# A hybrid decoder layer on 8 cores: the prompt sequence worked through in three parts instead of two halves

**Trace summary.** The page is one execution under the profiler, slowest core; times in us unless marked ns, Lnnn a source line. Parts: engine busy times, 40 slices in busy tenths (PEclk is TensorE's granted clock), DMA queues, the critical chain, the costliest instruction groups (busy, mean ns, idle before and its releaser), DMA issues.

```text
span 3665.3 us, 58078 instructions; the slowest of 8 cores (3643.1 to 3665.3 us)
## 1 busy us (share of the span) xinstructions
PE 3523.0 (96%) x22576; PEld 2154.0 (59%) x22708; DVE 1342.2 (37%) x2432; ACT 684.8 (19%) x1274; POOL 291.8 (8%) x559
## 2 busy tenths in 40 slices
PE   5999999999999999999999989888899999999999
PEld 3666666666666444444444465357466666666666
DVE  2434333333332334333333314355324343333333
ACT  2211000000464001100000332555530000000000
POOL 0100000010000101111110000000001000010000
PEclk9999999999999999999999999988799999999999
DMA  6755635353644775569683673543255435353535
GB/s 146 119 79 90 108 56 95 55 94 66 135 111 88 113 126 95 101 107 146 111 136 66 148 176 78 122 104 107 65 122 87 72 61 93 58 93 64 87 58 128
DMA packets 139817, 363.50 MB, mean 99 GB/s; under 512 B 38016, under 2 KB 66048, under 8 KB 116512
## 3 DMA queue, kind: packets, MB, share of 16 engines
q0 software_dynamic: 78912, 278.96, 46.4%
q1 hardware_dynamic: 60640, 80.82, 7.2%
HBM read 605.19 MB, written 33.46 MB: 174 GB/s over the span
## 4 chain that ended last, share of the span: by engine, by line
PE 92%; DMA 4%; issue 1%; ACT 1%; SPq 1%; DVE 1%; ACTq 0%; DVEq 0%; POOLq 0%
PE ps L625 51%; PE ps L651 24%; PE ps L1734 3%; PE ps L1326 3%; PE ps L939 2%; PE ps L528 2%; PE ps L1281 2%; PE ps L908 2%; DMA arena<-w1d 1%; DMA arena<-xpT 1%; PE ps L1301 1%; DMA o_wv<-arena 1%; PE ps L1575 1%; PE ps L1591 1%; PE ps L1601 1%
## 5 line engine op out<-in xcount | busy, mean ns | idle before, releaser
L625 PE MATMUL ps<-arena 128*128 128x347 bf16 (+2 forms) x11200 | 1857.4, 328 | 5.4 <-DVE arena L710 0.9
L625 PEld LDWEIGHTS ps<-arena 128*128 128x128 bf16 x11264 | 1100.5, 98 | 748.9 <-issue 2.6
L651 PE MATMUL ps<-arena 128*128 128x347 bf16 (+2 forms) x5596 | 946.2, 328 | 12.8 <-DMA arena<-w1d 7.1
L651 PEld LDWEIGHTS ps<-arena 128*128 128x128 bf16 x5632 | 549.0, 98 | 385.1 <-issue 15.1
L725 DVE SCALAR_TENSOR_TENSOR arena<-ps,arena 128x347 f32<-128x347 f32 (+2 forms) x768 | 432.0, 563 | 540.2 <-PE ps L651 538.9
L675 ACT ACTIVATE arena<-arena 128x347 f32<-128x347 f32 (+2 forms) x352 | 185.8, 528 | 2263.0 <-DVE arena L710 2262.8
L710 DVE TENSOR_TENSOR arena<-ps,arena 128x347 f32<-128x347 f32 (+2 forms) x352 | 198.0, 563 | 710.9 <-PE ps L625 698.8
L715 DVE TENSOR_TENSOR arena<-arena,ps 128x347 bf16<-128x347 f32 (+2 forms) x352 | 197.1, 560 | 288.8 <-PE ps L625 284.5
L712 DVE TENSOR_TENSOR arena<-arena 128x347 f32<-128x347 f32 (+2 forms) x352 | 198.4, 564 | 272.8 <-ACT arena L675 272.8
L542 ACT ACTIVATE arena<-arena 128x347 bf16<-128x347 f32 (+5 forms) x339 | 170.1, 524 | 227.0 <-DVE arena L1477 109.5
L528 PE MATMUL ps<-arena 128*128 128x347 bf16 (+3 forms) x324 | 109.2, 355 | 68.8 <-ACT arena L542 66.6
(11 more groups left out here) (169 smaller groups left out, 1366.2 us busy)
## 6 DMA issues: line engine op xcount, KB each, us to landing
arena<-w1gu POOLq DMA_DIRECT2D x88, 1024.0 KB, 10.0
arena<-w2gu POOLq DMA_DIRECT2D x44, 1024.0 KB, 8.3
arena<-win POOLq DMA_DIRECT2D x36, 1024.0 KB, 9.6
arena<-w1d POOLq DMA_DIRECT2D x128, 256.0 KB, 5.3
arena<-ctile POOLq DMA_DIRECT2D x80, 256.0 KB, 7.4
arena<-w2d POOLq DMA_DIRECT2D x64, 256.0 KB, 4.7
arena<-w1d POOLq DMA_DIRECT2D x64, 192.0 KB, 4.6
hscr<-arena SPq DMA_DIRECT2D x16, 520.0 KB, 4.1
```

Of the source, the lines that this page charges most:

```text
L625: m = e.matmul(ps[:, :n], lhsT=self.WP[q % 4][:, k * NCH + ko, :], rhs=XN[:, ko, t0:t0 + n], start=(ko == 0), stop=(ko == NCH - 1))
L651: m = e.matmul(ps[:, :n], lhsT=WD[d % 4][:, k, :], rhs=ACTB[:, k, t0:t0 + n], start=(k == 0), stop=(k == gn - 1))
```

**Old kernel.**

| what | value |
| --- | --- |
| median of 3 runs | 3658.35 us (3656.25 to 3854.41) |
| span of the profiled execution, slowest core | 3665.3 us (its fastest core 3643.1 us) |
| TensorE (PE) busy | 3523.0 us, 96% |
| VectorE (DVE) busy | 1342.2 us, 37% |
| ScalarE (ACT) busy | 684.8 us, 19% |
| DMA, mean share of 16 engines, rate | 0.46 + 0.07 + 0.004, 99 GB/s |
| HBM read | 605.19 MB, 174 GB/s over the span |
| chain of waits, share on PE | 92% |

**Reference program.**

```python
def _swiglu(x, wg, wu, wd):
    return (jax.nn.silu(x @ wg) * (x @ wu)) @ wd          # D 2048, D_FF 5632

h = x + 0.5 * _swiglu(_rms(x, g_ffn1), w1_gate, w1_up, w1_down)
z = _rms(h, g_mix) @ w_in                                 # width 4608
qa, ka, va, u, v, qm = jnp.split(z, IN_SPLITS, axis=-1)
oa = combine(dilated attention of qa, ka, va)             # (128,1), (512,4), (2048,16); 8 heads x 128
ob = _sgu_prompt(u, v, w_s, b_s)                          # chunks of 128 positions
om = _mem_attend(qm, mk, mv)                              # 256 memory tokens
h = h + concat(_rms(oa), _rms(ob), _rms(om)) @ w_out
y = h + 0.5 * _swiglu(_rms(h, g_ffn2), w2_gate, w2_up, w2_down)
```

**Patch.** The sequence is cut into parts of 640, 704 and 704 positions. Both cores of a pair run the first SwiGLU (P0, 656 columns) and the mixing block and output product over part one. The next pass (P1, 704 columns) differs by core: the core with index 0 in its pair runs the second SwiGLU over part one, with the second SwiGLU's weights behind the names `wxgu` and `wxd`; the other runs the first SwiGLU over part two, with the first one's. Its input is chosen with masks that are 1 or 0 by core (`mask_dve`, `sel_dve`, and the scale in `out_dve`). A middle stage makes keys and values of 704 positions from what the mask leaves: of part one again on the one core, of part two on the other. Then both cores run the first SwiGLU over the last 704 positions that they own (part two or three; P2), the mixing block, the output product and the second SwiGLU (P3, 720 columns with the sample tokens). All passes have 2 column tiles. The attention has 6 and then 8 items of scores per head, where it had 10; its accumulators are opened by a first matmul and no longer cleared by VectorE. The 80 cache tiles go half into P1 and half into P2.

The diff, cut to its core:

```diff
-TP = 1024
 TS = 16
-T = TP + TS
+NA, NB = 640, 704
+T = NB + TS
+CTX = 3 * NB
 EPS = 1e-6
 SCALE = 128 ** -0.5
 NEG = -30000.0
 N_BUCKETS = 32
 REL_MAX_DIST = 2048
 
-T3 = [(0, 347), (347, 347), (694, 346)]
-T2 = [(0, 512), (512, 512)]
+T1 = [(48, 328), (376, 328)]
+TA = [(64, 320), (384, 320)]
+TO = [(64, 288), (352, 352)]
+TB = [(0, 352), (352, 352)]
+TC = [(16, 352), (368, 352)]
+T4 = [(0, 360), (360, 360)]
+TILES = {"P0": T1, "P1": TB, "P2": TC, "P3": T4}
+NEXT = {"P0": "n1a", "P1": "n1x", "P2": "n1c", "P3": None}
+FIRST = {"P0": "n0a", "P1": "n0x", "P2": "n0c", "P3": "n2s"}
 FGROUPS = [(0, 6), (6, 6), (12, 8), (20, 8), (28, 8), (36, 8)]
...
-        for p, wgu in (("P0", self.w1gu), ("PK", None), ("P1", self.w1gu), ("X", None), ("O", None), ("P2", self.w2gu)):
-            if p == "PK":
-                for s in range(8):
-                    slab((p, s), self.win[4 + s])
-            elif p == "X":
-                for s in (8, 9, 10, 11, 14, 15, 12, 13, 16, 17, 4, 0, 5, 1, 6, 2, 7, 3):
-                    slab((p, s), self.win[s])
-            elif p == "O":
-                for s in range(8):
-                    slab((p, s), self.wout[s])
-            else:
-                pl = 0
-                for g0, gn in FGROUPS:
-                    for f in range(g0, g0 + gn):
-                        slab((p, f), wgu[f])
+        def ffn_slabs(p, wgu):
+            pl = 0
+            for g0, gn in FGROUPS:
+                for f in range(g0, g0 + gn):
+                    slab((p, f), wgu[f])
+                    self.step_slabs(p, pl, slab)
+                    pl += 1
+                for m in range(16):
+                    self.wd_of[p, g0, m] = self.n_wd
+                    self.n_wd += 1
+                    if m % 2:
                         self.step_slabs(p, pl, slab)
                         pl += 1
-                    for m in range(16):
-                        self.wd_of[p, g0, m] = self.n_wd
-                        self.n_wd += 1
-                        if m % 2:
-                            self.step_slabs(p, pl, slab)
-                            pl += 1
+
+        def mix_slabs(st):
+            for s in (8, 9, 10, 11, 14, 15, 12, 13, 16, 17, 4, 0, 5, 1, 6, 2, 7, 3):
+                slab(("X", st, s), self.win[s])
+            for s in range(8):
+                slab(("O", st, s), self.wout[s])
+
+        ffn_slabs("P0", self.w1gu)
+        mix_slabs(0)
+        ffn_slabs("P1", self.wxgu)
+        for s in (4, 5, 6, 7, 8, 9, 10, 11, 14, 15):
+            slab(("PK", s), self.win[s])
+        ffn_slabs("P2", self.w1gu)
+        mix_slabs(1)
+        ffn_slabs("P3", self.w2gu)
+
...
-        self.ffn_pe(e, "P0", T3, "n0P", "n1P", [5, 6, 7])
-        self.prev_pe(e)
-        self.ffn_pe(e, "P1", T2, "n0", "n1", [6, 7])
-        self.mix_pe(e)
-        self.attn_pe(e)
-        self.catnorm_pe(e)
-        self.out_pe(e)
-        self.ffn_pe(e, "P2", T3, "n2", None, [])
+        self.ffn_pe(e, "P0")
+        self.mix_pe(e, 0)
+        self.attn_pe(e, 0)
+        self.catnorm_pe(e, 0)
+        self.out_pe(e, 0)
+        self.ffn_pe(e, "P1")
+        self.mid_pe(e)
+        self.ffn_pe(e, "P2")
+        self.mix_pe(e, 1)
+        self.attn_pe(e, 1)
+        self.catnorm_pe(e, 1)
+        self.out_pe(e, 1)
+        self.ffn_pe(e, "P3")
 
...
+    def sel_dve(self, e, m, g0):
+
+        e.wait_ge(self.hm_in[m % 2], 16 * (m // 2 + 1))
+        for ti, (t0, n) in enumerate(TB):
+            k = 2 * m + ti
+            e.wait_ge(self.dve_freed, self.banks.freed["P1", "d", g0, m, ti])
+            if k >= 3:
+                e.wait_ge(self.sq_full, self.sq_no["n1x", (k - 3) // 2, (k - 3) % 2] + 1)
+            e.scalar_tensor_tensor(out=self.selb[k % 3][:, :n], in0=self.R[:, m, t0:t0 + n], scalar=self.cst[:, C_M1:C_M1 + 1],
+                                   in1=self.hmb[m % 2][:, t0:t0 + n], op0=ALU.mult, op1=ALU.add).then_inc(self.sel_set, 1)
 
...
+    def mask_dve(self, e, c):
+
+        e.wait_ge(self.xb_in[c % 3], 16 * (c // 3 + 1))
+        if c >= 3:
+            e.wait_ge(self.hm_out[c % 3], 32 * (c // 3))
+        for ti in range(2):
+            e.wait_ge(self.dve_freed, self.banks.freed["P0", "d", FGROUPS[LAST][0], c, ti])
+        m0 = self.cst[:, C_M0:C_M0 + 1]
+        e.tensor_scalar(out=self.hmo[c % 3], in0=self.R[:, c, 0:NB], scalar1=m0, scalar2=None, op0=ALU.mult)
+        e.scalar_tensor_tensor(out=self.xb[c % 3], in0=self.R[:, c, 0:NB], scalar=m0, in1=self.xb[c % 3], op0=ALU.mult, op1=ALU.add).then_inc(self.hm_set, 1)
+
...
+    def mask_sp(self, e, c):
+        e.wait_ge(self.hm_set, c + 1)
+        e.dma_start(out=self.hmsk[c], in_=self.hmo[c % 3]).then_inc(self.hm_out[c % 3], 16)
+        e.dma_start(out=self.hsel[c], in_=self.xb[c % 3]).then_inc(self.hm_out[c % 3], 16)
+        if c + 3 < NCH:
+            e.wait_ge(self.hm_out[c % 3], 32 * (c // 3 + 1))
+            e.dma_start(out=self.xb[c % 3], in_=self.xbT[c + 3]).then_inc(self.xb_in[c % 3], 16)
+
...
+                if st == 0:
+                    e.scalar_tensor_tensor(out=self.R[:, m, t0:t0 + n], in0=ps[:, :n], scalar=self.cst[:, C_M0:C_M0 + 1], in1=hb[:, t0:t0 + n],
+                                           op0=ALU.mult, op1=ALU.add).then_inc(self.dve_freed, 1)
+                else:
+                    e.tensor_tensor(out=self.R[:, m, t0:t0 + n], in0=ps[:, :n], in1=hb[:, t0:t0 + n], op=ALU.add).then_inc(self.dve_freed, 1)
...
+            "wxgu": w1gu if half else w2gu, "wxd": w1d if half else w2d,
```

More of the change, by code:

```diff
@@ L178, in layout @@
         self.RB = al([NCH, T], BF16)
+        act_off = al.off
+        self.ACTB = al([8, T], BF16)
+        wd_off = al.off
+        self.WD = [al([8, 128], BF16) for _ in range(4)]
         r_off = al.off
@@ L181, in layout @@
         free_off = al.off
[L184 to L194, removed]
+        self.XN = {"P0": self.RA, "P1": self.RA, "P2": self.RB, "P3": self.RB}
+        self.MX = (self.RA, self.RB)
+        self.CAT = (self.RB, self.RA)
+        al = at(b_off, act_off)
         self.memN = al([NCH, 256], BF16)
-        assert al.off <= r_off
         al = at(free_off)
@@ L281, in semaphores @@
         self.wd_in = [sem("wd_in%d" % i) for i in range(4)]
-        self.x_in = [sem("x_in%d" % i) for i in range(16)]
+        self.x_in = [sem("x_in%d" % i) for i in range(8)]
         self.sq_full, self.sq_used = sem("sq_full"), sem("sq_used")
@@ new lines, in tables @@
+        ffn_slabs("P0", self.w1gu)
[6 more added lines that the diff above has]
+        ffn_slabs("P3", self.w2gu)
+        self.vb_no, n = {}, 0
+        self.vo_no, out = {}, [0, 0]
+        self.vbo_no, bout = {}, [0, 0]
+        for st in range(2):
+            nb = (5, 6)[st]
+            for s in range(4):
+                for b in range(nb):
+                    n += 1
+                    self.vb_no[st, s, b] = n
+                for half in range(2):
+                    u = 2 * s + half
+                    parts = 2 if st and half else 1
+                    out[half] += 16 * parts
+                    bout[half] += 32 * parts
+                    self.vo_no[st, u], self.vbo_no[st, u] = out[half], bout[half]
@@ L638, in ffn_pe @@
             if gi == LAST and nxt is not None:
-                self.norm_begin_pe(e, nxt, tiles, stat_banks)
-                self.banks.use = [b for b in range(8) if b not in stat_banks]
+                self.norm_begin_pe(e, nxt, tiles)
             for ds in range(8):
@@ L689, in ffn_act, with ffn_dve @@
                 self.rst_act(e, nxt, ti, t0, n)
-    def ffn_dve(self, e, p, tiles, norm, which):
+    def ffn_dve(self, e, p):
+        tiles, norm = TILES[p], FIRST[p]
         nt = len(tiles)
         _, rst, _ = self.norm_of(norm)
+        if p == "P2":
+            for k in range(2):
+                e.wait_ge(self.nb_out[k], 64)
         pl = 0
@@ L1040, in tiles_pool @@
     def tiles_pool(self, e, p, pl):
-        while p == "P1" and self.n_tile < 80 and self.tile_place[self.n_tile] <= pl:
+        while self.n_tile < 80 and p in ("P1", "P2") and self.tile_place[self.n_tile] <= (p, pl):
             i = self.n_tile
             if i == 0:
-                for k in range(2):
-                    e.wait_ge(self.nb_out[k], 64)
-                    e.wait_ge(self.vb_out[k], 128)
-                e.wait_ge(self.kn_set, 24)
+                e.wait_ge(self.dve_freed, self.banks.freed["o", 0, 15, 1])
@@ new lines, in mix_dve, with k_out_no @@
+                e.wait_ge(self.rdm_set, 8 * st + k + 1)
+                e.wait_ge(self.psum_full, self.banks.full["mo", st, k])
+                e.tensor_tensor(out=CAT[:, 12 + h, t0:t0 + n], in0=self.bank_of(("mo", st, k))[:, :n], in1=self.rden[k % 2][:, :n], op=ALU.mult).then_inc(self.dve_freed, 1)
+    def k_out_no(self, st, i):
+        own = [j for j, it in enumerate(self.mix_items()) if it[0] == "K" and j % 6 == i % 6]
+        return 16 * (len(own) * st + sum(1 for j in own if j <= i))
@@ new lines, in mix_sp @@
+    def mix_sp(self, e, st):
```

(127 more changed lines are left out.)

1440 lines of the change are left out of this document (778 added, 662 removed).

**Outcome.** Slower: a run takes 3.7% more time than it did.

The changed kernel takes 3797.45 us (median of 4 runs, 3789.18 to 3853.27) against 3659.18 us before. The ratio is 1.0368, with a 95% interval of 1.0343 to 1.0392: 3.7% slower, or 135 us. The forecast was 3595 us. In the profiled execution the span went from 3665.3 to 3794.3 us, 129 us more. Comparisons of times leave disturbed executions out, which is why a ratio need not be that of two medians.

The account below looks back on a forecast made before the run. TensorE was taken to bound the kernel where the change acts. From 3658 us, 296 came off for fewer columns, 208 came back in the mixing and middle stages and 25 for boundary and weights: 3595 us, range 3530 to 3680.

Parts of the forecast that it names:

- Step 1: In the passes: columns fall from 3104 to 2784, tiles of 328 to 360 columns take 139 to 153 ns, removing 296 us.
- Step 2: In the passes: one more pass boundary, and weights that must come faster, give 25 us more.
- Step 3: In the projections: growth from 296 to about 450 us, with a start of its own, a mask and two stores.
- Step 4: Other stages: attention and norms from 178 to 230 us, output product 124 to 162, middle stage 138 to about 102.
- The strongest case against the forecast: Weight stream in the passes: a queue holding only some 95 GB/s, passes of 728 us, kernel about 3900 us; thought unlikely.

**Why the prediction was wrong.**

The forecast was 3595 us (3530 to 3680); the kernel took 3797 us. It was wrong in its direction too. Two terms of the sum failed. One more pass boundary and "weights that must come faster" were put at 25 us and cost 127 us. The projections were to grow by 154 us and grew by 236 us. Together that is 184 of the 202 us between forecast and time.

**The main cause of the measured outcome:** the smaller matmul tiles ask for the same weights in less time, four passes read them instead of three, and the transfers that choose the second pass's input (the masked copies that `mask_dve` and `mask_sp` make, and their reloads) were added in stages where others already waited for DMA. TensorE then waits, and is at half clock for a while behind the long waits. With these copies left out of the first mixing block and half of each gate-up slab loaded, the kernel was 0.34% faster than before (ratio 0.9966) and not 3.7% slower; with the reloads of the mask's input at the end of the second pass left out too, 0.9% faster (0.9907). These three together are 169 us of the changed kernel's 3797 us, more than the 135 us that it lost. The fewer matmul columns are a real gain and the second mixing block a real cost; with the three taken away they leave a gain of about 34 us, where the forecast said 63 us. These runs leave out work that the result needs: they price the transfers, and are no kernels to be used.

**Step 1, "the change removes 296 us" from the passes by fewer columns: the matmuls' sizes held, the stages did not.** Matmuls of 328, 352 and 360 columns ran at 139, 149.5 and 152.5 ns, as the line through the two old forms said. The busy time of the two matmul groups fell by 240 us (2803.6 to 2563.9 us) and not by 296, in part because some ran at half clock. TensorE's idle time in the passes rose from 33 to 113 us. The passes fell by 169 us, not by 271 us (296 less 25). The next step has the reason.

**Step 2, "weights that must come faster" and one more boundary for 25 us: the step that failed first.** It measured 127 us (296 less 169). The forecast took the rate that was needed, about 112 GB/s, beside a stage that had 116 GB/s at a DMA share of 0.68, and read the rest of the share as room. The passes in fact moved 110 to 150 GB/s at shares of 0.62 to 0.82, and with them the waits for weight tiles of the down projection came to 62 us, from about 9 us before. A mean share under 1 did not show whether a 192 or 256 KB tile, in one of four buffers and in one queue with 1 MB slabs, comes back within the 7 to 10 us that four of them last (four times 1.8 to 2.4 us). The median 256 KB tile still did (4.7 to 5.3 us from issue to landing before, 5.9 to 7.7 us after); the waits came from the late ones. Where six rows make a tile, the time from one request to the next fell from 2.65 to 1.8 us. With half of each gate-up slab loaded, the passes were 81 us shorter and these waits 18 us. With the masked copies and the reloads at the end of the second pass left out too, the four passes took 2620 us, 30 us above what the 296 us alone would give.

The strongest case against the forecast was in this place, but its mechanism was another, a queue that gives only 95 GB/s and a kernel of 3900 us. The queue of the weights moved 100 to 127 GB/s in the four passes, cache tiles and the next stage's slabs included, and the passes lasted 654 to 720 us, not 728 us each. The loss came from single late tiles.

**Step 3, the projections from 296 to 450 us: they took 532 us.** The second block's 237 us is its share of the 450 us by columns (236 us); the first block's 295 us is the miss. By columns alone 296 us would have become 389 us, so the forecast had about 61 us for the second start, the mask and the stores together. The masked copies stand in one queue with the stores of the values, whose buffers ScalarE needs, and TensorE waits for ScalarE: TensorE was idle 98 us in this stage, and 22 us with the copies left out, when the stage took 213 us. With 32 copies of the same size but nothing to wait for it took 272 us, and the 384 KB stores of values landed 20.6 us after their issue, 4.5 us without copies. With all waits and steps but mostly 64 of 704 columns it took 251 us. Both the bytes and the order cost. The run with copies and no waits was expected to show that the order is nearly all of it, and did not.

The Trainium skill ("DMA: Bandwidth & Descriptors", section "Issuing engines are not separate DMA queues") says that transfers of the sync, scalar and GpSimd queues run on the same 16 DMA engines and interleave. The run with copies and no waits agrees: copies in the sync queue made the 1 MB weight slabs of GpSimd's queue land after a median of 10.7 us in this stage, 9.0 us without copies. No wait of TensorE in this stage is put down to those slabs; it was waiting for ScalarE, and ScalarE for the stores that stood behind the copies in the sync queue itself.

**Step 4, the other stages: right within 13 us.** Attention and norms took 243 us (forecast 230, before 178), the output products 163 us (162, before 124), the middle stage 97 us (102, before 138).

**The clock.** The forecast priced it only for the attention. The mean granted clock fell from 0.983 to 0.955. Behind long waits the matmuls ran at the lower of TensorE's two levels (1.2 and 2.4 GHz): after a wait of 6.7 us eight matmuls took 2.55 us, and 1.36 us before it. Not each wait did this: after one of 1.40 us eight took 1.35 us. In the first projections the clock was 0.85, and 0.95 once the copies were out. With the copies, the reloads and half the slabs left out the mean was 0.970 to 0.973, so waits are not all of it; the attention, now 243 us and not 178, was at 0.66 and 0.79 in its two parts. The Trainium skill ("TensorE: Matmul & The Clock Gate", section "HAM oscillation — how this bites in real kernels") describes this pattern, a DMA wait that drops the clock for the matmuls behind it. This trace agrees: behind a wait of 3.85 us for a down tile 48 matmuls took 182 ns each, and 149.5 ns clear of waits.

**What stays open.** What makes the rest of the waits in the passes (18 us for down tiles, with the halved slabs) was not separated. The cache tiles in the same queue can't be all of it, as 7.9 us lie in the first pass, which loads none; more than four buffers were not tried. Nor was it separated whether the slabs' bytes delay the down tiles by their order in the queue or by the load on the DMA engines. The kernel before was not run with half slabs, so a part of the 82 us that they gave may not come from the change; its passes had 33 us of idle time in all. It was not tried either whether the limit under the weight stream lies in the DMA engines or in HBM, where 229 GB/s were read on average, 174 GB/s before.

**What to carry to other kernels.**

When a change cuts the columns that each weight tile serves, price the weight stream again per buffer, not per stage: how long one tile is used, how many are ahead, and how late a landing was under the new load. Here the columns gave 240 us of matmul time and the waits gave 80 us of it back as idle time. Before adding a transfer to a stage, find who else waits on its queue, and add to each long wait of TensorE the matmuls at half clock behind it (about 2 us behind a wait of 6.7 us here).

**What the runs showed of the hardware that was not expected.**

In the first projections both parts of the masked copies cost by themselves (38 us with the waits and few bytes, 59 us with the bytes and no waits), and both together 82 us, less than the sum. The two largest costs, which lie in different stages, added almost exactly: leaving out the copies gave 66 us, halving the gate-up slabs 82 us, and both together 147 us. A mean DMA share of 0.73 to 0.82 was enough for TensorE to be 25 to 46 us idle in a pass of 650 to 720 us; at 0.55 to 0.68 with the halved slabs it was 8 to 27 us. In the second pass 25 us of the 46 and 21 us of the 27 are waits for squares behind the reloads at its end.
